# Two waits of the mixer taken apart, and attention work moved ahead of a rotation

### What does this kernel compute?

```python
# block 1
o_gla = rmsnorm(o_f + flip(o_b), gla_norm) * silu(gg)          # 4 heads of 256
o_ret = head_groupnorm(r_f + flip(r_b)) * silu(rg)             # 4 heads of 256
y = sigmoid(m_gla) * (o_gla @ w_branch_gla) + sigmoid(m_ret) * (o_ret @ w_branch_ret)
h_lat = h_lat + g1 * (y @ w_out)
h_lat = h_lat + g2 * hier_moe(modulate(rmsnorm(h_lat, norm_ffn), sh2, sc2))
# block 2
q_n = _rope(_rms_norm(q_nsa, nsa_qn_g), pos)                   # 8 heads of 64
idx_score = einsum(relu(q_i . k_i), w_i)                       # masked, causal
_, sel = lax.top_k(idx_score, 64)                              # the 64 best keys of each token
s = einsum(q, k) * ATTN_SCALE
p = exp(s - max) / sum(exp(s - max))                           # "division"
x = x + concat(o_dsa, o_nsa) @ w_out
x = x + cross_attention(x); x = x + square(relu(x @ w_ff_in)) @ w_ff_out
```

### What was edited?

The transposes wait for the two scaled halves of their own head in place of all sixteen. The first projection tile is computed in four pieces over the contraction, each waiting for the part of `yT` that it reads. `turn_heads` rotates both token halves with one instruction each in place of two. In attention the division of step 1 and two rounds run ahead of `queries_turned(1)`; the rounds of steps 2 and 3 stay, and those of steps 6 and 7 fall away.

```diff
             spread("mod2", None, 0)
-            pe.wait_ge(og_ready, 16)
             for k in range(8):
                 b = fresh(f"ot{k}")
+                pe.wait_ge(og_ready, 2 * k + 2)
                 for n in range(2):
                     for j in range(NT):
                         mm = pe.transpose(b[:, 256 * n + 128 * j:256 * n + 128 * j + 128],
...
-            pe.wait_ge(y_done, 8)
             for j in range(4):
-                token_rows(f"wo{j}", tile(), yT)
+                if j == 0:
+                    w = tile()
+                    b = fresh("wo0")
+                    for c in range(4):
+                        pe.wait_ge(y_done, 2 * c + 2)
+                        mm = token_chunk(b, w, yT, c)
+                    mm.then_inc(sum_ready, 1)
+                else:
+                    token_rows(f"wo{j}", tile(), yT)
...
             def turn_heads(src, dst, kind, n, ta=ta, tb=tb):
-                for i in range(NT):
-                    gc, gs = (turn_tables[:, kind, f, i, :].unsqueeze(1).broadcast_to([P, n, HD]) for f in range(2))
-                    a, b = (v[:, 512 * i:512 * i + n * HD].rearrange("p (h e) -> p h e", h=n) for v in (ta, tb))
-                    T(dve.tensor_tensor(a, src[:, i, :, :], gc, ALU.mult))
-                    T(dve.tensor_tensor(b[:, :, 0:32], src[:, i, :, 32:64], gs[:, :, 0:32], ALU.mult))
-                    T(dve.tensor_tensor(b[:, :, 32:64], src[:, i, :, 0:32], gs[:, :, 32:64], ALU.mult))
+                gc, gs = (turn_tables[:, kind, f, :, :].unsqueeze(2).broadcast_to([P, NT, n, HD]) for f in range(2))
+                a, b = (v[:, 0:NT * n * HD].rearrange("p (i h e) -> p i h e", i=NT, h=n) for v in (ta, tb))
+                T(dve.tensor_tensor(a, src, gc, ALU.mult))
+                T(dve.tensor_tensor(b[:, :, :, 0:32], src[:, :, :, 32:64], gs[:, :, :, 0:32], ALU.mult))
+                T(dve.tensor_tensor(b[:, :, :, 32:64], src[:, :, :, 0:32], gs[:, :, :, 32:64], ALU.mult))
                 settle()
-                a, b = (v.rearrange("p (i c) -> p i c", i=NT)[:, :, 0:n * HD].rearrange("p i (h e) -> p i h e", h=n) for v in (ta, tb))
-                for i in range(NT):
-                    ins = dve.tensor_tensor(dst[:, i, :, :], a[:, i, :, :], b[:, i, :, :], ALU.add)
-                    if i == 0:
-                        T(ins)
-                return ins
+                return dve.tensor_tensor(dst, a, b, ALU.add)
...
             pair_masked(0)
             pair_masked(1)
             pair_weighted(0)
+            pair_weighted(1)
+            top_round()
+            top_round()
             queries_turned(1)
             for s in range(2, STEPS + 1):
                 if s == 4:
                     queries_root(1)
                 if s < STEPS:
                     pair_masked(s)
                 if s == 4:
                     compressed_masked()
                 elif s == 5:
                     compressed_weighted()
                 elif rounds.n < 8:
                     top_round()
-                pair_weighted(s - 1)
+                if s >= 3:
+                    pair_weighted(s - 1)
```

### Where does the old version spend its time?

How to read it: one execution, slowest core, us unless ns; L and a number is a source line. 1 busy time by engine, 2 the same in 40 slices (tenths; PEclk the granted TensorE clock), 3 DMA queues, 4 the chain that set the end, 5 groups by cost and what they waited for, 6 DMA issues and landing times.

```text
span 1243.2 us, 16530 instructions
## 1 busy us (share of the span) xinstructions
PE 1176.6 (95%) x6732; PEld 873.2 (70%) x6732; DVE 409.4 (33%) x1018; ACT 322.9 (26%) x739; POOL 31.6 (3%) x56
## 2 busy tenths in 40 slices
PE   7999999999999989999999999889777989999997
PEld 6788888888878788775555555467655858887443
DVE  2324334122322221241111111126786532225445
ACT  3481011053322220141111221243465241000000
POOL 0000000000000002000000000014000000000000
PEclk9999999999999989989999999989879999999999
DMA  9923213312346864529999999534200423444430
GB/s 388 406 90 136 77 69 126 113 62 104 129 172 273 319 273 148 237 85 365 411 422 422 417 425 375 204 102 139 99 1 1 166 71 136 151 154 161 177 135 34
DMA packets 34153, 241.66 MB, mean 194 GB/s; under 512 B 3898, under 2 KB 4154, under 8 KB 5804
## 3 DMA queue, kind: packets, MB, share of 16 engines
q1 hardware_dynamic: 32940, 234.46, 48.5%
q0 software_dynamic: 720, 3.12, 0.7%
q10 hardware_dynamic: 432, 3.23, 0.6%
HBM read 239.74 MB, written 1.05 MB: 194 GB/s over the span
## 4 chain that ended last, share of the span: by engine, by line
PE 88%; DVE 5%; ACT 3%; DMA 2%; issue 1%; SPq 0%; DVEq 0%; ACTq 0%
PE bank L1318 22%; PE bank L1345 12%; PE bank L1327 10%; PE bank L1709 9%; PE bank L2059 6%; PE bank L1732 5%; PE bank L1671 3%; PE bank L1680 3%; PE bank L1390 2%; DMA ring<-in_stream 2%; PE bank L1410 1%; PE bank L1584 1%; PE bank L1529 1%; PE bank L1581 1%; PE bank L2031 1%
## 5 line engine op out<-in xcount | busy, mean ns | idle before, releaser
L1318 PE MATMUL bank<-arena,ring 128*128 128x256 f32 x736 | 159.3, 379 | 0.0
L1318 PEld LDWEIGHTS bank<-arena,ring 128*128 128x128 f32 x736 | 139.8, 190 | 19.0
L1318 PE MATMUL bank<-hTl,ring 128*128 128x256 f32 x512 | 112.8, 379 | 0.0
L1318 PEld LDWEIGHTS bank<-hTl,ring 128*128 128x128 f32 x512 | 97.0, 190 | 16.9 <-issue 4.3
L696 ACT ACTIVATE arena<-bank 128x512 f32<-128x512 f32 x70 | 41.4, 597 | 237.6 <-PE bank L1318 211.4
L1345 PE MATMUL bank<-ring,arena 128*128 128x256 f32 x432 | 95.9, 379 | 1.0 <-ACT arena L1177 0.7
L1345 PEld LDWEIGHTS bank<-ring,arena 128*128 128x128 f32 x432 | 81.8, 190 | 12.6 <-ACT arena L1177 1.0
L1327 PE MATMUL bank<-ring,arena 128*128 128x256 f32 x384 | 86.5, 385 | 3.2 <-DVE arena L2368 2.2
L1327 PEld LDWEIGHTS bank<-ring,arena 128*128 128x128 f32 x384 | 73.6, 193 | 14.8 <-DVE arena L2368 2.6
L1709 PE MATMUL bank<-ring,arena 128*64 128x256 f32 x512 | 57.0, 381 | 0.0
L1327 PE MATMUL bank<-ring,hTl 128*128 128x256 f32 x256 | 56.9, 380 | 0.0
(11 more groups left out here) (506 smaller groups left out, 1707.6 us busy)
## 6 DMA issues: line engine op xcount, KB each, us to landing
ring<-in_stream SPq DMA_DIRECT2D x163, 1024.0 KB, 6.8
arena<-in_stream SPq DMA_DIRECT2D x38, 1024.0 KB, 9.4
hTl<-in_stream SPq DMA_DIRECT2D x9, 1024.0 KB, 8.2
hTc<-in_stream SPq DMA_DIRECT2D x9, 1024.0 KB, 9.9
consts<-in_consts ACTq DMA_DIRECT2D x1, 3081.0 KB, 15.5
arena<-in_mem SPq DMA_DIRECT2D x1, 1024.0 KB, 5.7
arena<-in_x SPq DMA_DIRECT2D x1, 1024.0 KB, 19.3
arena<-in_ctx SPq DMA_DIRECT2D x1, 1024.0 KB, 21.4
```

What stands on the lines that cost most here:

```text
L1318: mm = pe.matmul(b[:, 256 * n:256 * n + 256], w[:, k, 128 * n:128 * n + 128], h[:, k, :], start=(k == 0), stop=(k == KD - 1))
```

### What were the times without the change?

| | |
|---|---|
| device time, median of 3 runs | 1247.18 us (1245.37 to 1247.18) |
| profiled execution | 1245.46 us, span 1243.2 us |
| granted TensorE clock, mean | 0.977 |
| busy share of the span | PE 95%, DVE 33%, ACT 26%, POOL 3% |
| chain that ended last | PE 88%, DVE 5%, ACT 3%, DMA 2%, issue 1% |

### What did the forecast say?

TensorE was taken to set the pace, with 88% of the span in the chain of waits. The terms 4.5 + 3 + 5.3 + 0.5 summed to 13.3 us saved, so 1234 us, between 1228 and 1241.

### What happened to the run time?

Run time went down by 1.1%.

| | before | after |
|---|---|---|
| device time, median | 1246.28 us (1244.08 to 1247.18, 4 runs) | 1232.23 us (1229.52 to 1234.32, 4 runs) |
| span of the profiled execution | 1243.2 us | 1229.6 us |
| granted TensorE clock, mean | 0.977 | 0.984 |

The ratio after to before is 0.9894, with a 95% interval of 0.9875 to 0.9913. The medians lie 14.05 us apart, and the ratio alone gives 13.2 us.

What follows compares the result with a forecast made beforehand.

Steps and rivals of the forecast that it cites:

- Head transposes start behind the first two scalings: Mixer output: 32 transposes, which waited 3.8 us for all sixteen scalings, start about 3.6 us earlier; with clock 4.5 us.
- First projection tile in pieces: First projection tile: ready work covers its 2.2 us wait for the last sum, part of lost clock returns; 3 us.
- Division of step 1 ahead of the rotation: Attention: division and two rounds fill VectorE's idle time before the last rotation; transposes behind it skip the division wait; 3 us.
- Two rounds out of steps 6 and 7: Attention: two rounds and the bias leave steps where VectorE has no gaps (3.9 us); 2.3 us counted as saved.
- One rotation instruction for both halves: Rotation: one instruction for both halves saves 0.25 us in each of two places on the path.
- The way to the other side: Delayed rotation holds ScalarE back, later steps become ScalarE-bound, clock stays low, first two savings vanish: 1250 us; chance of slower 0.04.

### Why the prediction came out right, and the step that missed

The forecast was 1234 us, 13.3 us less; measured were 1232.23 us, 14 us less (ratio 0.9894, 0.9875 to 0.9913). The main cause is that TensorE, which carries 88% of the chain of waits, lost three waits on VectorE (3.8, 2.2 and 4.3 us), and that at the end of the mixer the low clock behind the first two went with them. The three stages with these waits shrank by 5.1, 4.1 and 4.6 us of the 13.6 us between the two spans. Over the whole span 6.0 us are idle time of TensorE and 7.6 are busy time of the same 6732 instructions, 1.5 of it in a stage that got no shorter; the mean granted clock rose from 0.977 to 0.984.

- **Head transposes start behind the first two scalings, 4.5 us (3.6 of waiting, 0.9 of clock).** Right in mechanism. The stage shrank by 5.1 us, and with this edit alone by 5.0 us (whole kernel 0.9967). The wait is worth 3.0 us and the clock 1.9: with the wait kept and throwaway products in it, the stage took 15.90 us at a granted clock of 1.00, against a median of 17.79 us in five profiles with the bare wait and 12.91 with the wait split. The forecast split it 3.6 to 0.9. The 32 transposes took 4.41 us at the full clock, where they had taken 6.66. The Trainium skill says on its page "TensorE: Matmul & The Clock Gate", section "HAM oscillation — how this bites in real kernels", that a wait between bursts of products, if it is long enough, lets the clock drop, so that the next burst starts slow. The traces of this stage agree: 0.69 to 0.81 behind the bare wait of 3.8 us, 1.00 behind the filled and the split one.
- **First projection tile in pieces, 3 us (2.2 of waiting, part of 1.9 of clock).** Right in mechanism, and in size for the whole time. The stage shrank by 4.1 us in the pair of profiles, but this edit alone moved the whole time by 2.9 us (ratio 0.9977, 0.9967 to 0.9988). The pause costs 2.5 us always (71.61 to 69.14), and another 1.6 to 1.7 only in executions where the clock falls behind it: the first two tiles took 15.69 and 15.77 us in two profiles with the unchanged wait and 14.08 in three others. The profile of before was one of the expensive ones, and that the forecast's 3 us lies between the two is in part luck.
- **Division of step 1 ahead of the rotation, 3 us.** Right to a tenth up to the transposes of step 1, which came 2.99 us earlier after those of the first heads (19.08 against 22.07 us), 0.27 of it from the shorter rotation; with the new order and the old rotation it was 2.70 us. With the division moved and the rounds left where they were it was 3.54 us (18.53).
- **Two rounds out of steps 6 and 7, another 2.3 us.** This is the step that failed. The prediction took VectorE for the limit of these steps because its row of operations had no gaps, and it gave the moved rounds no price at their new place beyond a late rotation. The measure here is the stretch from the transposes of the first four query heads to the first transposes of the compressed probabilities, which fall into step 7. It took 47.37 us before, 42.38 with the division moved alone, 42.77 with the two rounds moved too, and 46.16 with the rounds moved alone. So the division alone carries the whole attention gain (5.0 us), and moving the rounds on top of it adds nothing (whole kernel 0.9965 and 0.9968). The rounds moved alone gave 0.9990 of the whole, an interval that holds 1. The timelines show why. Without the rounds the part of the stretch where they had stood took 6.46 us in place of 7.90: 1.4 us less, not 2.3, for 3.9 us of VectorE's work. There TensorE then waited 1.18 and 1.11 us for ScalarE's copies, where with the rounds it had waited 1.65 us for VectorE and 2.04 us for ScalarE. Against this, the rounds ahead of the rotation put the transposes of step 1 0.84 us later, and the bias that follows the eighth round moved from step 7 to in front of the division of step 2, for another 0.99 us.
- **One rotation instruction for both halves, 0.25 us in two places.** Right: 2.42 to 2.15 us in each place, read from the two profiles alone.
- **The way to the other side, 1250 us, by ScalarE held back and a clock that stays low.** The delay did occur: with the new order alone the transposes of the last rotated heads came 0.96 us later (18.03 us after the first heads' ones, 17.07 before). Against the kernel before it was outweighed, because the wait for the division behind it had been longer; against the division moved alone it cost the 0.84 us named above. The clock did stay low in attention (0.73 from 901 to 917 us), and after ran its attention stage in 70.70 us, where the same order took 69.16 us in a run where the clock was up. The 1.5 us between them lie behind the compressed transposes, where after was as slow as before (27.9 us each).

The total fitted partly by luck, because errors had opposite signs: attention with its rotation was counted 0.9 us too high (5.8 against 4.9), the two mixer places 1.7 us too low (7.5 against 9.2 in this pair of profiles), and a stage that the change does not touch took 0.5 us more. The three parts measured alone add up to 0.88% of the time, the whole change to 1.06%. An estimate for the rotation, which was not tried alone, is 0.04%, from its two times 0.27 us; the rest is within the intervals.

### What carries over to other kernels?

When an engine carries nearly the whole chain, take its list of waits and split each wait on "all of it" into waits on the part that is read next. Price such a wait at its idle time, plus the slower work behind it read at both clock levels, and take several profiles, as that second part comes and goes.

To use a gap of another engine, move into it the operation that the critical engine waits for behind it. Other work in the gap can delay what comes next: here two rounds moved along with the division gained 1.4 us where they had stood and lost 1.8 us ahead of that. An engine without gaps is not thereby the limit. If a wait can't be removed, harmless products in it can be tried: here they gave 0.15%.

### What did the runs show of the hardware that was not expected?

A kernel got faster by doing more: 13 products of 128x256 whose results nobody reads took the time from 1244.66 to 1242.14 us (0.9975 to 0.9995), with a granted clock of 1.00 behind the pause ahead of the head transposes, where 0.69 to 0.81 was seen without them.

The fall of the clock behind one and the same pause is not fixed. Behind 2.2 us of idle time ahead of the first projection tile the granted clock of the next 6.9 us was 0.76 in two profiles and 1.00 in three others with the same code there. What makes the difference stays open; it moved that stage by 1.6 us.
